# Block 0 of the expert layer: 128 instead of 48 weighted sums on VectorE

**Profile.** How to read it: one execution, slowest core, us unless ns; L and a number is a source line. 1 busy time by engine, 2 the same in 40 slices (tenths; PEclk the granted TensorE clock), 3 DMA queues, 4 the chain that set the end, 5 groups by cost and what they waited for, 6 DMA issues and landing times.

```text
span 2775.8 us, 26857 instructions
## 1 busy us (share of the span) xinstructions
PE 2437.5 (88%) x8530; PEld 1359.7 (49%) x8530; DVE 1590.1 (57%) x3736; ACT 899.7 (32%) x2386; POOL 800.3 (29%) x705
## 2 busy tenths in 40 slices
PE   6999999978999778799889899898898988887786
PEld 3555554355888543455444465443554444343332
DVE  2320022211478776788656798556787557666674
ACT  3100121021123332454423554334544324343332
POOL 0111100000123122343333343334343334444452
PEclk9999999988999889899999999999999999999999
DMA  6222315865799789999999999999999999999996
GB/s 258 99 99 99 114 54 218 331 245 214 279 352 376 291 329 426 407 409 383 426 426 426 423 385 407 427 426 426 411 372 424 426 426 410 422 426 427 427 424 282
DMA packets 144576, 945.78 MB, mean 341 GB/s; under 512 B 17026, under 2 KB 28546, under 8 KB 40370
## 3 DMA queue, kind: packets, MB, share of 16 engines
q0 software_dynamic: 96928, 687.39, 60.0%
q1 hardware_dynamic: 34274, 208.44, 19.1%
q10 hardware_dynamic: 13232, 48.24, 4.4%
HBM read 908.82 MB, written 35.19 MB: 340 GB/s over the span
## 4 chain that ended last, share of the span: by engine, by line
PE 32%; DMA 26%; DVE 10%; ACT 4%; issue 2%; DVEq 2%; POOL 1%; ACTq 1%; POOLq 0%
DMA ring<-in_peer_uv,e_idx 25%; PE e_acc L1766 15%; PE e_acc L1695 5%; DVE ring L1898 4%; PE e_qs L1781 3%; PE e_B L1677 2%; DMA e_wb<-in_w_out 2%; PE e_A L1677 1%; ACT e_diag L1625 1%; POOL ring L1509 1%; DVEq L1900 1%; DVE e_f L1914 1%; ACT e_coef L1618 1%; PE e_A L943 0%; ACT e_mg L1003 0%
## 5 line engine op out<-in xcount | busy, mean ns | idle before, releaser
L1766 PE MATMUL e_acc<-ring,e_diag 128*128 128x512 f32 x2368 | 1122.8, 621 | 213.5 <-ACT e_diag L1625 213.3
L1509 POOL DMA_INDIRECT ring<-in_peer_uv,e_idx x640 | 760.3, 1188 | 1426.8 <-PE e_acc L1766 1024.3
L1898 DVE CUSTOM_DVE_ANT_0 ring<-ring,e_xb 128x1024 f32<-128x1024 f32 x640 | 775.1, 1224 | 437.5 <-DMA ring<-in_peer_uv,e_idx 416.5
L1766 PEld LDWEIGHTS e_acc<-ring,e_diag 128*128 128x128 f32 x2368 | 450.3, 197 | 800.2 <-issue 481.8
L1615 ACT ACTIVATE e_act<-e_dots 128x2 f32<-128x2 f32 x320 | 65.1, 204 | 754.0 <-DVEq L1900 751.6
L534 PE MATMUL pj<-held,ring 128*128 128x512 f32 x512 | 225.2, 593 | 0.0
L1625 ACT ACTIVATE e_diag<-ident,e_coef 128x128 f32<-128x128 f32 x592 | 206.1, 394 | 21.5 <-issue 0.7
L568 PE MATMUL pj<-ring,held 128*128 128x512 f32 x352 | 158.9, 607 | 11.3 <-DMA ring<-in_w_big 9.1
L1618 ACT ACTIVATE e_coef<-e_act,e_gate 128x1 f32<-128x1 f32 x640 | 153.8, 287 | 22.8 <-issue 0.7
L1781 PEld LDWEIGHTS e_qs<-e_h2T,e_w_head 128*128 128x128 f32 x1280 | 150.7, 195 | 10.8 <-issue 10.4
L1781 PE MATMUL e_qs<-e_h2T,e_w_head 128*128 128x128 f32 x1280 | 152.1, 278 | 0.8 <-ACT e_h2T L1594 0.8
(11 more groups left out here) (397 smaller groups left out, 2284.6 us busy)
## 6 DMA issues: line engine op xcount, KB each, us to landing
e_wb<-in_w_out SPq DMA_DIRECT2D x60, 1024.0 KB, 8.9
e_w_head<-in_w_q ACTq DMA_DIRECT2D x39, 1024.0 KB, 8.8
ring<-in_w_big SPq DMA_DIRECT2D x18, 2048.0 KB, 8.8
ring<-in_w_mod SPq DMA_DIRECT2D x8, 2048.0 KB, 12.2
ring<-in_peer_uv,e_idx POOLq DMA_INDIRECT x640, 13.1
wm<-in_w_mod SPq DMA_DIRECT2D x4, 2048.0 KB, 18.1
e_m<-scratch_mod_rows SPq DMA_DIRECT2D x15, 512.0 KB, 15.7
e_m<-scratch_xbcT SPq DMA_DIRECT2D x7, 1024.0 KB, 13.6
```

The source lines that it names most:

```text
L1509: nc.gpsimd.indirect_dma_start(expert[:, u % RING, :], None, dr["peer_uv"], bass.IndirectOffsetOnAxis(idx[:, h % 4, s:s + 1], 0)).then_inc ...
L1766: mm = nc.tensor.matmul(acc[:, c * 512:(c + 1) * 512], diag[:, v % RING, :], expert[:, v % RING, D + c * 512:D + (c + 1) * 512], start=Fal ...
L1898: nc.vector.tensor_tensor_reduce(expert[:, u % RING, 0:D], expert[:, u % RING, 0:D], xb[p % 2][:, :], 1.0, 0.0, ALU.mult, ALU.add, dots[:, ...
```

**Old kernel.**

| | us |
|---|---|
| median of 3 runs | 2779.46 |
| lowest, highest | 2779.38, 2780.43 |
| span of the profiled execution | 2775.8 |
| TensorE matmul busy | 2437.5 (88%) |
| VectorE busy | 1590.1 (57%) |
| ScalarE busy | 899.7 (32%) |
| GpSimd busy | 800.3 (29%) |
| DMA, mean rate | 341 GB/s |

**Reference program.**

```python
def peer_ffn(h, w_q, keys1, keys2, u_tab, v_tab):
    def block(xb):                                    # 128 tokens x 1024
        ...                                           # scores of 8 heads, the best 16 experts e of each
        gate = jax.nn.softmax(sc, axis=-1)
        act = jax.nn.gelu(jnp.einsum('thkd,td->thk', u_tab[e], xb), approximate=False)
        return jnp.einsum('thk,thkd->td', gate * act, v_tab[e])
    return lax.map(block, tok)
```

**Modification.** The list says for each step u whether its product is VectorE's. Before, these are all 32 steps of heads 0 and 1 and every fourth step of heads 2 to 5, 48 in all; now they are all 128 steps of block 0. Blocks 1 to 4 keep theirs on TensorE. For a pair of steps that is wholly VectorE's, ScalarE writes no diagonal matrix. TensorE still clears and closes its sum of block 0, and VectorE still adds it.

```diff
-ON_VECTOR = [u < 2 * TOPK or u < 6 * TOPK and u % 4 == 0 for u in range(HEADS * TOPK)]
+ON_VECTOR = [u < HP * TOPK for u in range(HEADS * TOPK)]
```

**Forecast.** VectorE was to bound heads 2 to 7 of block 0, with 363.2 us of work in a stretch of 351.7. The stretch's +59 us less 21 us back in block 1 gave +38, so 2818 us, range 2795 to 2845.

**Outcome.** New time over old: 1.0207, so slower.

| us | before | after |
|---|---|---|
| median | 2779.94 | 2836.43 |
| lowest, highest | 2779.38, 2784.09 | 2833.24, 2843.23 |
| span of the profiled execution | 2775.8 | 2832.4 |

The ratio is 1.0207, 95% interval 1.0191 to 1.0224: the change costs 56.5 us. (The median before is now that of four runs. Later medians of the kernel before are those taken beside each run; the ratios are what is compared.)

The account below looks back on a forecast made before the run.

Parts of the forecast that it names:

- no relief from TensorE: Heads 2 to 7 of block 0: TensorE drops 158.9 us of its 289.93, is far from a limit; no gain counted.
- the size of the stretch, 363 + 48 = 411 us: Heads 2 to 7 of block 0: 363 us of VectorE work plus 48 us of idle time kept, 59 us more.
- each new product adds a gap: Heads 2 to 7 of block 0: each product adds a gap and a coefficient wait, so 48 us of idle stays.
- its case for a faster kernel: Block 0: freed TensorE ends short waits too (+11.5 us), full ring returns 21 us: about 2770 us; faster 0.06.
- the 21 us that block 1 was to give back: Start of block 1: gathers run ahead, up to 8 full slots at 2.6 us each, worth 21 us.

**Why the prediction was right, and its one wrong term.**

The forecast was slower, 2818 us in a range of 2795 to 2845; the kernel went from 2779.94 to 2836.43 us (ratio 1.0207, 1.0191 to 1.0224).

**The main cause.** VectorE's work in heads 2 to 7 of block 0 sets the time of that stretch. It was 260.4 us in a stretch of 351.7; 80 products of 1.285 us make it 363.8, and the stretch takes 411.4. Shown three ways. With 80 empty instructions of the same size added to VectorE of the kernel before, and TensorE's products and slot releases left where they were (its granted clock was 0.87 there, for 0.91), the kernel took 2844 us (ratio 1.0220, where the change has 1.0207). With VectorE's 96 products of that stretch (the 80 moved ones and the 16 that it had) cut to half their width in the changed kernel, which is 51 us less work with every wait kept, 41 us came back (ratio 1.0059). With TensorE's matmuls put back beside the changed kernel as products with zeros, its granted clock rose again from 0.67 to 0.85 and nothing came back (ratio 1.0214).

**Right: no relief from TensorE.** The forecast gave no value to the matmuls that TensorE drops (158.9 us of busy time). That held: the kernel that kept them and only added work to VectorE has a ratio of 1.0203 to 1.0237, which overlaps the change's 1.0191 to 1.0224.

**Right: the size of the stretch, 363 + 48 = 411 us.** The forecast kept those 48 us of VectorE's idle time that had not ended with a gather, and let the gather waits (43.4 us) fill. Measured: 363.8 busy and 47.6 idle, the gather waits down to 3.9 us. That VectorE became the limit was reasoned; that the sum came out to the microsecond is in part luck, as the 48 are not the same 48. The gaps ahead of the products went up from 9.3 to 18.8 us, and 3.9 us of waits for gathers stayed; but the rest of the idle time, waits of the scan's steps for ScalarE and TensorE above all, went down from 38.6 to 24.9 us (the two longest from 7.4 and 3.5 us to 0.2 and 0.1). The forecast held that each new product adds a gap, but named the shorter waits only in its case for a faster kernel.

**Wrong: the 21 us that block 1 was to give back.** The forecast said that with VectorE as the limit the gathers run ahead and block 1 starts with up to 8 full slots, and counted them as if there had been none before. Block 1 took 400.8 us instead of 403.5: 2.7 us, not 21. The premise failed: the ring let the gathers run hardly further ahead. GpSimd waited for slots as long as before (259.0 us in the stretch, 239.5 before), only now for VectorE. At the start of block 1 (step 128) 5 gathers beyond that step had been issued in both kernels. With the products made by VectorE, behind the next two dot products, that is all that a ring of 8 slots allows: two slots hold the pair whose products are still to be made, and one the step itself. Of those 5, 1 had landed before the change and 3 after: two full slots more, not eight. In bytes it is about one: from the dot product of step 32 to that of step 128 the queue of the gathers moved 100.1 MB before and 101.3 MB after, and 1.1 MB at 415 GB/s is 2.7 us, as much as came back. The 60 extra microseconds of the stretch went by with the DMA engines idle more of the time (share 0.82 for 0.92; 131.2 MB before, 131.8 after), and block 1, with a DMA share of 1.00, can't make up for that: the lag of a dot product (how much later it starts than in the kernel before) was 57.7 us at the start of block 1 and 56.6 at the last step. A fuller ring would not have been enough either: the kernel with the empty instructions began block 1 with 5 full slots, and its lag went only from 66.9 us (step 130) to 66.2 (step 256). Its DMA share over the first 32 steps of block 1 was 0.92, for 0.97 in the kernel before: with the ring full, the next gathers had to wait for slots, and the lead was not kept. That this is why it gave back so little is a reading of the traces and was not tried by itself. The wrong term makes nearly all of the 18 us by which the middle of the forecast was too low; without it the sum would have been 2839 us.

**Products do not cost the same.** With only heads 2 to 5 moved (48 products) the kernel lost 16.7 us (ratio 1.0060); the 32 of heads 6 and 7 make the other 40. The forecast looked at the stretch as a whole. In heads 2 to 5 VectorE had waits to fill (busy 179.7 of 254.2 us before the change); heads 6 and 7 were busier to begin with (80.75 of 97.5 us), so there most of a product's time is added to the kernel's: 35 us of lag for 32 x 1.285 = 41 us of work.

**What to carry to other kernels.**

Before work is moved to an idler engine, add its busy time in that very stretch to the time of what is moved: here 260 + 103 us exceed the 352 that the stretch lasts, although that engine was 57% busy over the whole kernel. Of its idle time, the waits that the longer stretch lets fill go away (here those for gathers), and the gaps between its instructions stay or grow. And before counting on a prefetch to pay a stall back, count the buffers that are full, not only issued, where the stall ends, before and after (here 1 and 3 of 8), and ask what releases the next ones: here the loss stayed to the end but for about 3 us.

**What the runs showed of the hardware.**

- TensorE's granted clock went with its work, and its fall cost nothing that these runs show. It was 0.91 (of 2.4 GHz, a mean over stretches at 1.2 and at 2.4 GHz) with TensorE busy 290 of 352 us, 0.67 with 186 of 411, and 0.85 with 313 of 417 us once matmuls with zeros were put back; the time of that last kernel and the changed one's were the same within the intervals. The Trainium skill, "TensorE: Matmul & The Clock Gate", Part 1, says that the clock is set by how busy the array has been; the three stretches agree.
- The multiply-and-add with a coefficient per partition took 1.285 us for 1024 columns and 0.751 us for 512: half the columns are 58% of the time. The Trainium skill, "VectorE: DVE Perf Modes", in the section on the TRN2 errata, says that instructions of VectorE that read from SBUF pay a fixed extra cost each, whatever their size. The two sizes fit a fixed part, though they don't tell what it is made of: the step from 512 to 1024 columns takes 0.534 us, which leaves about 0.22 us that does not depend on the width, an estimate from these two times.
- The issue of a gather on GpSimd got longer: 1.10 us on average in the stretch before (105.9 us / 96) and 1.46 us after (140.5 / 96), 1.24 us with the empty instructions and 1.17 with the half-wide products. The profile's times on GpSimd are rough. It goes up with VectorE's work, but not by that alone, and what makes it was not tried. The kernel with the empty instructions lost as much at 1.24 us as the changed one at 1.46, and GpSimd spent 259 us of the changed stretch waiting for slots, so it is not what sets the time.
